# DeltaNet's triangular inverse by 64x64 products instead of 32x32 blocks, its transpose by whole-array transposes, its decays spread by one product of 512 columns

### What does this kernel compute?

```
g = jnp.cumsum(g.reshape(b, h, n, c), axis=-1)                       # c = 64
decay = jnp.where(causal, jnp.exp(jnp.where(causal, g[..., :, None] - g[..., None, :], 0.0)), 0.0)
kb = k * beta[..., None]
lmat = jnp.where(strict, jnp.einsum('bhnid,bhnjd->bhnij', kb, k) * decay, 0.0)
a = lmat + jnp.eye(c, dtype=F32)
u = lax.linalg.triangular_solve(a, v * beta[..., None], left_side=True, lower=True, unit_diagonal=True)
w = lax.linalg.triangular_solve(a, kb * jnp.exp(g)[..., None], left_side=True, lower=True, unit_diagonal=True)
attn = jnp.einsum('bhnid,bhnjd->bhnij', q, k) * decay
...
def step(state, xs):
    v_new = u_c - jnp.einsum('bhik,bhkv->bhiv', w_c, state)
    o_c = jnp.einsum('bhik,bhkv->bhiv', q_c, state) + jnp.einsum('bhij,bhjv->bhiv', attn_c, v_new)
    state = state * gl_c[..., None, None] + jnp.einsum('bhik,bhiv->bhkv', k_c, v_new)
```

### What does the change do?

The inverse is carried in 64x64 blocks from the first level on, 128 by 512 elements a visit, and has five levels after `first_z` (m = 1 to 5) instead of four and a separate last step. `across_l`, `make_fringe`, `invert` and `copy_inverse` are gone; the last `next_z` writes the inverse itself. `turn_z` is four transposes of 128x128, each over two neighbouring 64-column blocks and both partition halves. They leave block (half, column) at (column, half), so `times_l` and `correct_z` each have two parts, one within a partition half and one across (`across` = 0 and 1), with a semaphore between the parts. `spread_g` is one product of a block matrix of ones with the masked log decays, which POOL now makes (`step_g`). The constants grow by 832 columns (`tri64` 192, `level` 1152 for 480, less `ident32` 32).

```diff
@@ views
-        b.X, b.Y, b.kg = view(at, 256), view(at + 256, 256), b.dec
-        b.R, b.Z = view(at + 2560, 8, HEAD), view(at + 3072, 256)
+        b.Y, b.kg, b.X, b.Z = b.diff, b.dec, view(at + 2560, 512), view(at + 3072, 512)
@@ POOL
+            def step_g(n):
+                x, m = s.step[n % 2], turns(n)
+                if m >= 1:
+                    pool.wait_ge(att_ready[n % 2], m)
+                nc.gpsimd.tensor_tensor(wide(x.decT), masked(s.tri64, n), per_block(s.g, n), ALU.mult).then_inc(stepped[n % 2], 1)
...
+            for n in GROUPS_OF[0]:
+                step_g(n)
             for g, ns in enumerate(GROUPS_OF):
...
                 for n in ns:
                     kg(n)
+                if g + 1 < len(GROUPS_OF):
+                    for n in GROUPS_OF[g + 1]:
+                        step_g(n)
                 if g in (1, 2):
                     windows(pool, g - 1)
@@ ACT
-                nc.scalar.copy(s.step[n % 2].X, s.bank[3 * (n % 2)][:, 0:256]).then_inc(x_out[n % 2], 1)
-            def copy_inverse(n):
-                act.wait_ge(inverted[n % 2], turns(n) + 1)
+                nc.scalar.copy(s.step[n % 2].X, s.bank[3 * (n % 2)]).then_inc(x_out[n % 2], 1)
+            def copy_w(n):
+                act.wait_ge(w_made[n % 2], turns(n) + 1)
                 if n >= 4:
                     act.wait_ge(o_made, 2 * n - 6)
-                nc.scalar.copy(kept(n).Z, s.bank[3 * (n % 2) + 2]).then_inc(zf_out[n % 2], 1)
@@ DVE
-                nc.vector.tensor_tensor(x.Z, x.Z, b[:, 0:256], ALU.subtract).then_inc(z_ready[n % 2], 1)
-            def make_fringe(n):
...
+                dve.wait_ge(z_made[n % 2], LEVELS * turns(n) + m)
+                dve.wait_ge(z_ready[n % 2], (LEVELS + 1) * turns(n) + m)
+                if m == LEVELS and n >= 4:
+                    dve.wait_ge(o_made, 2 * n - 6)
+                nc.vector.tensor_tensor(x.Z if m < LEVELS else kept(n).Z, x.Z, b, ALU.subtract).then_inc(z_ready[n % 2], 1)
@@ PE
             def spread_g(n):
+                pe.wait_ge(stepped[n % 2], m + 1)
                 if m >= 1:
                     pe.wait_ge(w_out[n % 2], m)
...
-                            mm = nc.tensor.matmul(b[rows, at:at + HEAD], g, tri[r][rows, rows], start=True, stop=True)
-                mm.then_inc(spread[n % 2], 1)
+                nc.tensor.matmul(s.bank[3 * (n % 2)], s.block, s.step[n % 2].decT, start=True, stop=True).then_inc(spread[n % 2], 1)
...
             def turn_z(n, m):
-                for k in range(8):
-                    for q, rows in enumerate(quarter):
-                        cols = slice(32 * k, 32 * k + 32)
-                        mm = nc.tensor.matmul(b[rows, cols], x.Z[rows, cols], s.ident32[rows, :], start=True, stop=True)
+                for k in range(4):
+                    mm = nc.tensor.transpose(b[:, P * k:P * k + P], x.Z[:, P * k:P * k + P], s.ident)
                 mm.then_inc(x_turned[n % 2], 1)
...
+            def times_l(n, m, across):
+                x, b = s.step[n % 2], s.bank[3 * (n % 2) + 1]
+                if across:
+                    pe.wait_ge(y_half[n % 2], LEVELS * turns(n) + m)
+                else:
+                    pe.wait_ge(z_ready[n % 2], (LEVELS + 1) * turns(n) + m)
+                    pe.wait_ge(att_ready[n % 2], turns(n) + 1)
+                for k in range(4):
+                    for par in range(2):
+                        c = par ^ across
+                        mm = nc.tensor.matmul(b[half[c], cols_of(2 * k + par)], x.L[half[par], cols_of(2 * k + c)], x.Z[half[par], cols_of(2 * k + c)],
+                                              start=True, stop=True)
+                mm.then_inc((y_half, y_made)[across][n % 2], 1)
+            def correct_z(n, m, across):
+                if across:
+                    pe.wait_ge(z_half[n % 2], LEVELS * turns(n) + m)
+                else:
+                    pe.wait_ge(x_out[n % 2], LEVELS * turns(n) + m)
+                    pe.wait_ge(y_ready[n % 2], LEVELS * turns(n) + m)
...
-                for m in range(1, LEVELS):
+                for m in range(1, LEVELS + 1):
                     for n in ns:
+                        times_l(n, m, 0)
                         turn_z(n, m)
-                        times_l(n)
+                        times_l(n, m, 1)
```

More of the change, by code:

```diff
@@ L1629, in turn_l @@
                 for k in range(8):
-                    for q, rows in enumerate(quarter):
-                        at = k * HEAD + own(n, q)
-                        mm = nc.tensor.matmul(b[rows, 32 * k:32 * k + 32], x.L[rows, at:at + 32], s.ident32[rows, :], start=True, stop=True)
+                    for rows in half:
+                        mm = nc.tensor.matmul(b[rows, cols_of(k)], x.L[rows, cols_of(k)], s.ident64[rows, :], start=True, stop=True)
                 mm.then_inc(l_turned[n % 2], 1)
@@ L1643, in turn_z @@
                 mm.then_inc(x_turned[n % 2], 1)
-            def times_l(n):
+            def times_l(n, m, across):
                 x, b = s.step[n % 2], s.bank[3 * (n % 2) + 1]
-                pe.wait_ge(att_ready[n % 2], turns(n) + 1)
-                for k in range(8):
-                    for q, rows in enumerate(quarter):
-                        cols, at = slice(32 * k, 32 * k + 32), k * HEAD + own(n, q)
-                        mm = nc.tensor.matmul(b[rows, cols], x.L[rows, at:at + 32], x.Z[rows, cols], start=True, stop=True)
-                mm.then_inc(y_made[n % 2], 1)
@@ L1655, in across_l @@
-            def across_l(n):
-                x, b = s.step[n % 2], s.bank[3 * (n % 2) + 1]
-                for r in range(2):
-                    for p, c in BLOCKS:
-                        k, to = block_of(n, r, p, c), 32 * (4 * r + 2 * p + c)
-                        for q, rows in enumerate(quarter):
-                            other = quarter[q ^ 1]
-                            at = k * HEAD + 32 * ((q % 2) ^ 1)
-                            mm = nc.tensor.matmul(b[other, to:to + 32], x.L[rows, at:at + 32], x.Z[rows, 32 * k:32 * k + 32], start=True, stop=True)
-                mm.then_inc(y_made[n % 2], 1)
@@ L1667, in correct_z @@
-            def correct_z(n, m):
-                x, b = s.step[n % 2], s.bank[3 * (n % 2) + 2]
-                pe.wait_ge(x_out[n % 2], LEVELS * turns(n) + m)
-                pe.wait_ge(y_ready[n % 2], (LEVELS - 1) * turns(n) + m)
-                for k in range(8):
-                    for q, rows in enumerate(quarter):
-                        cols = slice(32 * k, 32 * k + 32)
-                        mm = nc.tensor.matmul(b[rows, cols], x.X[rows, cols], x.Y[rows, cols], start=True, stop=True)
-                mm.then_inc(z_made[n % 2], 1)
@@ L1796, in _ @@
                             make_o(i + 3)
-                for n in ns:
-                    turn_z(n, LEVELS)
-                    across_l(n)
-                for n in ns:
-                    invert(n)
                 for n in ns:
```

124 lines of the change are left out of this document (52 added, 72 removed).

### What did one profiled run look like?

How to read it: one execution, slowest core, us unless ns; L and a number is a source line. 1 busy time by engine, 2 the same in 40 slices (tenths; PEclk the granted TensorE clock), 3 DMA queues, 4 the chain that set the end, 5 groups by cost and what they waited for, 6 DMA issues and landing times. The chain is left out here.

```text
span 1983.3 us, 46413 instructions
## 1 busy us (share of the span) xinstructions
PE 1598.4 (81%) x21172; PEld 1347.2 (68%) x21172; DVE 803.1 (40%) x1339; ACT 590.8 (30%) x907; POOL 223.5 (11%) x220
## 2 busy tenths in 40 slices
PE   6389999939998976677677999459999999999950
PEld 1289999927776546666664455158998998998950
DVE  0411342156665222232222334435555555555535
ACT  2411111055555101011112111034434444444421
POOL 0300000013100021361110000310000000000012
PEclk9689999968999876676678999669999999999985
DMA  9430010055101410000004121736666666666536
GB/s 291 36 86 22 22 64 23 6 106 168 22 1 50 152 43 4 7 4 4 4 4 152 65 64 64 244 86 232 220 227 224 221 232 220 221 232 220 201 121 224
DMA packets 134985, 227.54 MB, mean 115 GB/s; under 512 B 49761, under 2 KB 61025, under 8 KB 134785
## 3 DMA queue, kind: packets, MB, share of 16 engines
q1 hardware_dynamic: 120387, 174.20, 28.4%
q0 software_dynamic: 9792, 33.57, 4.5%
q10 hardware_dynamic: 4608, 16.78, 2.1%
HBM read 190.25 MB, written 35.26 MB: 114 GB/s over the span
## 5 line engine op out<-in xcount | busy, mean ns | idle before, releaser
L2367 PE MATMUL psum<-hgT_high,unit_high 128*128 128x256 f32 x1024 | 290.7, 284 | 2.0 <-ACT hgT_high L2277 2.0
L2368 PE MATMUL psum<-hgT_low,unit_high 128*128 128x256 f32 x1024 | 290.7, 284 | 0.0
L2369 PE MATMUL psum<-hgT_high,unit_low 128*128 128x256 f32 x1024 | 290.6, 284 | 0.0
L2322 DVE TENSOR_TENSOR unit_low<-arena,unit_high 128x2048 fp32r<-128x2048 f32 x96 | 214.3, 2287 | 76.5 <-ACT unit_high L2271 76.5
L2367 PEld LDWEIGHTS psum<-hgT_high,unit_high 128*128 128x128 f32 x1024 | 197.5, 193 | 3.0 <-ACT hgT_high L2277 2.4
L2368 PEld LDWEIGHTS psum<-hgT_low,unit_high 128*128 128x128 f32 x1024 | 197.4, 193 | 0.6
L2369 PEld LDWEIGHTS psum<-hgT_high,unit_low 128*128 128x128 f32 x1024 | 197.4, 193 | 0.0
L2271 ACT CAST unit_high<-arena 128x2048 fp32r<-128x2048 f32 x96 | 177.1, 1917 | 65.0 <-PEq L2678 55.2
L599 PE MATMUL psum<-w_high,hT_high 128*128 128x256 f32 (+3 forms) x504 | 142.7, 283 | 11.7 <-DVE w_low L556 11.7
L599 PE MATMUL psum<-w_high,hT_low 128*128 128x256 f32 (+3 forms) x504 | 143.1, 284 | 0.0
L599 PE MATMUL psum<-w_low,hT_high 128*128 128x256 f32 (+3 forms) x504 | 142.9, 284 | 0.0
(11 more groups left out here) (296 smaller groups left out, 2905.8 us busy)
## 6 DMA issues: line engine op xcount, KB each, us to landing
arena<-in_w_gate SPq DMA_DIRECT2D x32, 1024.0 KB, 9.3
arena<-in_w_up SPq DMA_DIRECT2D x32, 1024.0 KB, 5.6
arena<-in_w_down SPq DMA_DIRECT2D x32, 1024.0 KB, 8.1
arena<-in_w_ada SPq DMA_DIRECT2D x12, 2048.0 KB, 8.6
slot_rows<-arena ACTq DMA_DIRECT2D x32, 512.0 KB, 4.9
arena<-in_x_sample SPq DMA_DIRECT2D x16, 512.0 KB, 11.7
w_whole<-in_w_in SPq DMA_DIRECT2D x8, 1024.0 KB, 5.3
slot_rows<-arena POOLq DMA_DIRECT2D x14, 512.0 KB, 9.7
```

Source lines behind the costliest of these rows:

```text
L2322: nc.vector.tensor_tensor(s.unit_low[j % UNIT_X], s.unit_x[j % UNIT_X], s.unit_high[j % UNIT_H].bitcast(F32), ALU.subtract).then_inc(low_d ...
L2367: nc.tensor.matmul(out, w[0], x[0], start=first, stop=False)
L2368: nc.tensor.matmul(out, w[0], x[1], start=False, stop=False)
L2369: return nc.tensor.matmul(out, w[1], x[0], start=False, stop=last)
```

### How fast was the old version?

| | us |
|---|---|
| median of 3 runs | 1985.35 (1982.45 to 1987.65) |
| profiled execution, its own time | 1985.14 |
| its span in the trace | 1983.3 |
| the DeltaNet scan in it, from the first `spread_g` to the end of its last scan step | 354.1 (711.3 to 1065.4) |

### What happened to the run time?

New time over old: 0.9385, so faster.

| | before | after |
|---|---|---|
| median | 1985.23 us (1982.45 to 1987.65, 4 runs) | 1863.07 us (1862.05 to 1863.68, 4 runs) |
| ratio | | 0.9385, 95% 0.9368 to 0.9401 |
| profiled execution, its own time | 1985.14 us | 1863.68 us |
| its span | 1983.3 us | 1861.9 us |
| start of the DeltaNet scan's last DVE operation | 1064.74 us | 940.88 us |

The kernel is 122 us faster. So the direction and the place were right, and the size was not. The scan ends 123.9 us earlier, which is all of the gain: what precedes it takes 1.8 us more than before, and what follows its last DVE operation 2.5 more.

A forecast was written before the change was run, and what follows sets the result against it. The prediction took the number of TensorE instructions, arriving too slowly, to bound the DeltaNet scan. Group savings of 82.7 us and +1.5 for constants took 1985.1 to 1904 us, forecast range 1885 to 1925, wider range 1872 to 1948.

The forecast's parts named there:

- the chain through the level: One DeltaNet scan level, two visits, walked operation by operation: 6.0 us at the high clock, 9.0 at the low.
- as walked, at full clock: Rival: scan levels run at full clock, no cost for tile changes, decay_state hidden; 1876 us, chance 0.16.
- slower rival: Rival: in the levels, tiles of passes across the halves don't run side by side, clock low; 2090 us, chance 0.04.
- clock blend: Scan levels: seven tenths of the time at 2.4 GHz, three tenths at 1.2, giving 7.1 us a level.
- tile changes: Four changes per level between 64*64 tiles and the whole array, up to 0.1 us each, making 6.35.
- Heads: Spread to first turn_z of each group: 13.8 us, then 13.3 for groups 2 to 4, 8.8 for the last.
- Tails: End of each group, make_w and copy_w: 2.0 to 3.5 us, taken as 2.9, or 2.0 with one visit.
- Scan steps sticking out: Scan steps inside the levels stick out of TensorE's waits by 0.3 to 0.6 us a piece, 3.5 in all per group.
- DVE beside the pooling windows: decay_state, slowed beside pooling windows, stands ahead of next_z twice per group: +2 us in groups 2 and 3.
- Last group: Group 5, one visit: 8.8 + 30.5 + 2.0 = 41.3 us for 43.6, so -2.3.
- No gain in the last group: Sign listed for a right forecast: group 5 gets no faster, though the sum had -2.3 us there.
- The constants: 0.43 MB more in the first DMA, ahead of the load the first matmul waits for: +1.5 us.

The follow-up runs named there:

- turn_64: Changed kernel with turn_z made by 64x64 products with an identity in place of the transposes, 192 passes a level: 1873.63 us, ratio 0.9437.
- pad_count: Changed kernel with 60 more 32x32 products (120 passes) a visit and level, ahead of times_l's first half: 1993.23 us.
- pad_30: Changed kernel with 30 more 32x32 products (60 passes) a visit and level, 256 passes a level: 1918.82 us.

### Why was the prediction right in kind and wrong in size?

**Right, and shown.** The bound was the number of TensorE instructions in the levels; with 136 for 384 passes a level the stops are gone, and adding passes brings them and the old time back. The pass counts are exact. The next bound is the chain through the level, and "as walked, at full clock" it was put at 6.04 us; it is 6.02. It moves the way a chain does: one more `mask_y` costs 0.73 a level. The slower rival, passes across the halves that don't run side by side, is refuted: they take 0.024 to 0.032 us.

**The miss, 40 us, term by term.** The groups were forecast at 263.1 us in sum and took 220.4 from their spreads, and 1.0 for `step_g`.

- *The clock blend, the failed step.* "The clock follows the busy share", so three tenths of the time at 1.2 GHz, 7.1 us a level. In the levels it is 1.00 throughout, and the level takes 6.02: 20 x 1.08 = 21.6 us, half the miss. Of the 1.08 the blend itself is 0.3 x (9.0 - 6.35) = 0.8, or 16 us in all; the rest is the allowance for tile changes, next. The groups of before did show low share and low clock together, but each mixes a head and its levels. Cut finer, the heads of groups 2 to 5 were at full clock, those of groups 3 and 4 at a busy share of 79 and 77%, which is less than the 80% or more forecast for the new level. So even by the share the rows of before gave 1.00. These two heads as stretches:

```profile
857.40:870.80 13.40, 10.65 (x376) 10.11 (x371) 8.61 (x14) 4.14 (x8) 10.12 (x13) 1.00 0.02 4
934.70:948.00 13.30, 10.27 (x367) 9.78 (x363) 8.60 (x14) 4.14 (x8) 10.06 (x13) 1.00 0.01 2
```

Full clock had been given a chance of 0.16, and it was the case.

- *Tile changes*, in the 21.6: 4 x up to 0.1 a level, 6.35 for 6.0. They do show. The four transposes with the change behind them fill 0.58 us (739.10 to 739.69), forecast as 0.46, the first 16 passes 0.61 for 0.51, and `mask_y` of b starts 3.53 us into the level, not 3.27. But the passes behind it came quicker than the price for two tiles, 1.03 us to the start of `next_z` for 1.21 forecast. Two errors cancel in 6.02, so the walk's 6.04 is in part luck.
- *Heads*: 12.2 us from spread to first `times_l` in each full group (with 1.0 for `step_g` in the first) for 13.8 and 13.3 forecast: 3.9. This isn't the clock, since the forecast was built on heads that were at 1.00 from group 2 on. One term in it is seen to be wrong: the second operation of `first_z` on 512 columns was to take 1.4 us and takes 0.87 and 0.82 in group 3 (816.01, 817.51).
- *Tails*: 2.0 for 2.9 in four groups: 3.6. The 2.0 was the forecast's own value at the high clock.
- *Scan steps sticking out*: 46.1 - 12.2 - 5 x 6.02 - 2.0 = 1.8 in group 2, 2.4 and 1.6 in groups 3 and 4, for 3.5 each: 4.7. More of them fits into the two waits than was allowed for.
- *DVE beside the pooling windows*: `decay_state` did take 1.73 and 2.10 us in group 3, as forecast from the earlier trace rows. The first of them cost nothing (its level takes 6.64 us, the same one of group 2 6.63); the second stands in a level of 7.52 for 6.74, which is the 0.7 by which group 3 is longer than group 2 and is counted in the line above. Of the 4 us forecast for two groups no more was paid.

```profile
827.30 1.73 DVE L1511 TENSOR_TENSOR arena<-arena 128x256 f32<-128x256 f32 x1
...
840.08 2.10 DVE L1511 TENSOR_TENSOR arena<-arena 128x256 f32<-128x256 f32 x1
```

- *Last group*: 37.3 for 41.3. Its head took 8.9 us for 8.8, so the difference lies in the levels, 26.5 us for 30.5, 5.04 and 5.45 in turn (`next_z` at 911.01, 916.05, 921.50): 4.0. The clock blend is 0.3 x (6.3 - 5.1) x 5 = 1.8 of it, and 2.2 is scan steps that stick out less than the 2.9 to 4 forecast. "No gain in the last group" was wrong as well: the forecast's own sum had 2.3 there, and it was 6.3 us.

```profile
911.01 0.69 DVE L1496 TENSOR_TENSOR arena<-arena,psum 128x512 f32<-128x512 f32 x1 [1.26 <-PE psum L1652]
916.05 0.68 DVE L1496 TENSOR_TENSOR arena<-arena,psum 128x512 f32<-128x512 f32 x1
921.50 0.69 DVE L1496 TENSOR_TENSOR arena<-arena,psum 128x512 f32<-128x512 f32 x1 [2.10 <-PE psum L1652]
```

Together they are 41.8 of the 41.7 by which the groups were shorter than forecast. The constants, 1.5, could not be told from nothing, and the rest of the kernel, outside the groups, took 3 us more than before; that makes the 40 measured. About half of the 42 is the clock (16 in the levels, 3.6 in the tails, 1.8 in the last group). The other half is a row of allowances, for tile changes, heads, scan steps and pooling windows, that all erred to the same side. So the right clock alone would not have given the time. The rival at full clock says so: it took 27 us off and stood at 1876, 13 us above the result, with the heads, tails and scan steps left as they were (3.9, 3.6 and 4.7). The range began at 1872, 9 us above the result.

**The rules weighed.** That transposes do not count as activity ("TensorE: Matmul & The Clock Gate", Part 4, in the Trainium skill) had given about 1930. The levels have eight transposes and 1.00, and `turn_64` with none has the same clock, so the trace doesn't bear that forecast out. That a change of tiling mode drains TensorE ("TensorEngine Tiling (Array Packing)", Key Properties, in the Trainium skill) fits the 0.1 us seen at changes of shape, which is less than the 0.2 that the prediction worked out for a drain. `turn_64` is without those changes but has 56 passes more a level, so it doesn't measure them apart.

### What carries over to other kernels?

When TensorE stops with nothing to wait for at even intervals, count its instructions and not its work: fewer, larger products win even where they multiply more zeros, but only in the stretch where they follow each other without a wait. When such a bound goes, look for rows of the same stage in which it did not act, and price what remains at their clock; here they were the heads, at 1.00. Carry that guess through every term before setting the range, and look twice at allowances that all lean to one side, since they made half of the miss. A chain walked operation by operation from measured prices came to 6.04 us for 6.02, with two errors of 0.2 that cancelled; the factor laid over it for the clock was the larger error.

### What did the runs show of the hardware?

- Instructions reached TensorE at 29 ns a pass, two instructions each, in bursts of 256 (3.7 us for 128 passes in `pad_count` at 1.00, 3.8 in the mean before at 0.50). At 256 passes a level, which that rate brings about as fast as the work takes, there were stops of up to 1.25 us in three levels of four (`pad_30`).
- The low clock hardly mattered while the supply was the bound: 10.9 us for 376 passes at 1.00, 11.5 for 384 at 0.50. Where the supply was only just enough it did: 1.6 us in a level of `pad_30`.
- The granted clock of a level did not go by the busy share: 1.00 at 72% with stops up to 1.2 us, 0.88 to 0.92 at 70 to 74% with stops of 1.4, 0.83 at 82% with a stop of 0.95.
- 64x64 passes within a half and across the halves overlap. With both kinds in turn, 32 passes took 0.77 us in `turn_64` (733.22 to 733.99), 0.024 each, where one kind alone took 0.032. In these rows passes of `turn_z` (L1629) start between those of `times_l` (L1644) that stand ahead of them, one for one:

```profile
733.22 0.46 PE L1644 MATMUL psum<-arena 64*64 64x64 f32 x10
733.47 0.27 PE L1629 MATMUL psum<-arena 64*64 64x64 f32 x2
733.52 0.28 PE L1644 MATMUL psum<-arena 64*64 64x64 f32 x3
733.58 0.22 PE L1629 MATMUL psum<-arena 64*64 64x64 f32 x1
...
733.99 0.46 PE L1644 MATMUL psum<-arena 64*64 64x64 f32 x10
```
